# Two layout changes in a three-block transformer on one Trainium2 core: zero-padded queries for 64-feature attention heads, and the expert rows of U and V fetched in turns

## The chip, the cores and the metric

The kernel runs on one NeuronCore of one Trainium2 chip. Time is the device time of one execution in microseconds (us); "before" is the median of three executions. A profile is one further execution, recorded by the hardware profiler, with its own time. TensorE runs at one of two clock levels, 1.2 or 2.4 GHz; the profile calls them 0.50 and 1.00 of full speed.

## The reference

All arithmetic is float32. Sequence length 512 (four tiles of 128 tokens), model width 1024. The program has three parts; the change touches the middle of the first one and two attentions of the second.

The expert layer picks, for each token and each of 8 heads, 16 of 16,384 experts, and needs a row of 1,024 numbers of a table U and one of a table V for each:

```python
s = einsum('thpc,hpnc->thpn', q, keys)
v1, i1 = top_k(s[:, :, 0], 16);  v2, i2 = top_k(s[:, :, 1], 16)
cand = v1[..., :, None] + v2[..., None, :]            # 256 pairs a head
sc, pos = top_k(cand, 16);  idx = take_along_axis(cidx, pos)
gate = softmax(sc)
act = gelu(einsum('td,thkd->thk', xb, u_tab[idx]))    # one dot product per chosen row of U
out = einsum('thk,thkd->td', gate * act, v_tab[idx])  # weighted sum of the chosen rows of V
```

Two attentions have heads of 64 features. The differential attention has 4 heads with two query/key pairs each, `softmax(q1 k1 * scale + bias) - lam * softmax(q2 k2 * scale + bias)`, causal, with values of 128 features. The dilated attention has 12 heads in three groups, values of 64 features. A third one (called MLA here) has 8 heads of 96 features and values of 64 features; it is not changed.

## The kernel before

The work is a row of stages, one after the other, each a block in which every engine has its own list of instructions and waits on semaphores. All orders are written by hand.

**The expert stage** (function `experts`, L1443 to L1692) handles 4 tiles of 128 tokens; each token has 128 slots (8 heads x 16), so a tile needs 128 gathers from U and 128 from V. One gather fetches one row of 4 KB for each of 128 tokens (512 KB). It runs in eight passes: U rows of tile 0, V rows of tile 0, U rows of tile 1, and so on. All share one ring `ring` of 16 slots (`row_ring` in the profile). A pass is a loop of 8 turns of 16 slots.

- GpSimd (POOL) starts every gather, with an indirect DMA (L1502), whose row numbers are read from SBUF. Because a loop's turn has a run-time number, POOL first copies 8 row numbers to a fixed place (`idx_now`, L1495), waits, and reads them once with a one-element sum (`gatekeeper`, L1499), for each half turn of 8 gathers.
- VectorE (DVE) in a U pass forms one dot product per gather (`dot_rows`, L1523). In a V pass it adds slots 3, 7, 11 and 15 of each turn into x itself (`add_row`, L1534), and between them makes the choice of one head of the next tile (`Choice.sides`, `pairs`, `names`). In a loop the choice needs copies of its own (`scores_now`, `choice_gatekeeper`).
- ScalarE (ACT) applies the GELU to all 128 dot products at the end of a U pass (L1639), and in a V pass builds for each of the other 12 slots a diagonal matrix of the coefficients (`diag`, L1647).
- TensorE (PE) multiplies that diagonal with the V row and sums in PSUM (L1688); two products of 512 columns for a slot, each seen as two records in the profile. It has nothing to do in a U pass.

At the end each tile is taken from PSUM (`take`), normed and scaled (`mean`, `norm`).

**The attentions** share the function `attend` (L1783). A unit is one head and one tile of 128 queries. Its scores (L1804) are one product, keys as the moving operand; DVE masks them and finds the minimum (L1835), ACT takes the exponential (L1854), PE transposes (L1812), DVE copies (L1844), PE multiplies with the values (L1822). Two heads of 64 features lie in one tile, in partitions 0 to 63 and 64 to 127, so that a score product of `_diff` and `_dilated` reads only 64 partitions:

```python
r = slice(s_ * HS, (s_ + 1) * HS)
units.append(Unit(dqT[r, h, i * P:(i + 1) * P], dkT[r, h, 0:w], bias[:, h, S - w:S], ...
```

Ahead of `attend` both functions have a short block in which DVE makes bias tables; that of `_dilated` also waits for a transfer of tables.

Of the kernel before, what the change touches and what calls it, by code (L numbers as in the profile page):

```python
# [17 lines left out]
U32 = mybir.dt.uint32  # L18
ALU = mybir.AluOpType
# [1220 lines left out]
RING = 16  # L1240


class Choice:
# [3 lines left out]
    STEPS = 28  # L1247

    def __init__(self, dve, sb, scores, idx, gate, iota):
        self.dve, self.scores, self.idx, self.gate, self.iota = dve, scores, idx, gate, iota  # L1250
        self.mine = sb("scores_now", [P, 2, NKEYS])
# [12 lines left out]
        self.gatekeeper = sb("choice_gatekeeper", [P, 1])  # L1264

    def let_through(self):

        self.dve.tensor_copy(self.gatekeeper[:], self.iota[:, 0:1])

    def top16(self, done, values, rest, n, out, index):  # L1270

        dve = self.dve
        self.let_through()
# [3 lines left out]
        self.let_through()  # L1277
# [4 lines left out]
        self.let_through()  # L1282
# [3 lines left out]
        self.let_through()  # L1286
# [4 lines left out]
    def sides(self, done, t, h):  # L1291

        done(self.dve.tensor_copy(self.mine[:].rearrange("p a n -> p (a n)"),
                                  self.scores[:, t, bass.ds(h * (2 * NKEYS), 2 * NKEYS)]))
        done.wait()
        self.top16(done, self.mine, self.left, 2, self.top, self.topi)

    def pairs(self, done, t, h):
# [9 lines left out]
    def names(self, done, t, h, picked):  # L1308

        dve = self.dve  # L1310
        done(dve.tensor_scalar(self.gate[:, t, bass.ds(h * TOPK, TOPK)], self.best[:, 0, :], self.best[:, 0, 0:1], None,
# [21 lines left out]
        dve.tensor_copy(self.idx[:, t, bass.ds(h * TOPK, TOPK)], self.chosen[:, 0, :]).then_inc(picked, 1)  # L1333


def expert_scores(nc, chip, A, parts, scores, idx, gate, iota, ring, w, load):
# [5 lines left out]
    with ExitStack() as ctx:  # L1342
# [4 lines left out]
        with stage(nc, "keys_in", "iota_ready", "large", "small", "q_done", "q_out", "s_done", "s_out", "picked",  # L1347
# [7 lines left out]
            with nc.Block() as block:  # L1355
# [67 lines left out]
                @block.vector  # L1423
                def _(dve):
                    choice = Choice(dve, sb, scores, idx, gate, iota)
                    dve.wait_ge(iota_ready, 1)
                    for h in range(PH - 1):
                        dve.wait_ge(s_out, 2 * h + 2)
                        done = Steps(dve, v_step, h * Choice.STEPS)
                        choice.sides(done, 0, h)  # L1430
                        choice.pairs(done, 0, h)
                        choice.names(done, 0, h, picked)
                    dve.wait_ge(picked, PH - 1)


PASSES = tuple((kind, t) for t in range(TT) for kind in "uv")
TURNS = SLOTS // RING
HALF = RING // 2
ADDED = (3, 7, 11, 15)
MULTIPLIED = tuple(s for s in range(RING) if s not in ADDED)  # L1440


def experts(nc, chip, A, h2, scores, idx, gate, iota):  # L1443
# [6 lines left out]

    with ExitStack() as ctx:
        sb = lambda name, shape, dt=F32: ctx.enter_context(buffer(nc, name, shape, dt))
        ring = sb("row_ring", [P, RING, D])
        now = sb("idx_now", [P, RING], U32)
        dots = sb("dots_now", [P, RING])
        dot = sb("dots", [P, TT, SLOTS])
        coef = sb("coef", [P, TT, SLOTS])
        diag = sb("diag", [P, RING, P])
        zero = sb("zero", [P, P])
        sums = sb("gate_sum", [P, PH])  # L1460
        gatekeeper = sb("gatekeeper", [P, 1], U32)
        gain = sb("norm_f_gain", [P, D])
        junk = sb("norm_f_squares", [P, D])
        st = sb("norm_f_stats", [P, 4, TT])
        with stage(nc, *[f"row{i}" for i in range(RING)], "picked", "v_step", "idx_now_ready", "u_used",
                   "v_multiplied", "v_added", "dots_kept", "exped", "gelu_done", "coef_ready", "diag_ready", "zeroed",
                   "summed", "x_taken", "gain_in", "squared", "mean_ready", "rooted") as \
                (*row, picked, v_step, idx_ready, u_used, v_multiplied, v_added, dots_kept, exped, gelu_done,
                 coef_ready, diag_ready, zeroed, summed, x_taken, gain_in, squared, mean_ready, rooted):

            users = {"u": ((u_used, RING),), "v": ((v_multiplied, len(MULTIPLIED)), (v_added, len(ADDED)))}

            with nc.Block() as block:
                @block.sync
                def _(sp):
                    sp.dma_start(gain[:], A["norm_f_row"].partition_broadcast(P)).then_inc(gain_in, 16)

                @block.gpsimd
                def _(pool):
                    def turn(n, i, first=False):  # L1480
                        kind, t = PASSES[n]
                        for half in range(2):
                            lo = half * HALF
                            if not first:
                                for used, per in users[kind]:
                                    pool.wait_ge(used, i * per + (t * TURNS * per - per + (half + 1) * per // 2))
                            if n:
                                for used, per in users["v" if kind == "u" else "u"]:
                                    turns = TURNS * (t if kind == "u" else t + 1)
                                    pool.wait_ge(used, turns * per - per + (half + 1) * per // 2)  # L1490
                            if n == 0 and half == 0 and not first:
                                pool.wait_ge(picked, 1)
                            if n and kind == "u" and half == 0:
                                pool.wait_ge(picked, i + (t * PH - PH + 2))
# [1225 lines left out]
```

## Time and profile before

| | us |
|---|---|
| median of 3 executions | 3927.98 (3922.9 to 3945.14) |
| the profiled execution | 3941.99, of which its span is 3940.3 |
| expert stage, first gather to last scaling | 705.6 to 2317.8 |
| MLA, differential, dilated attention: first to last score product | 39.9, 80.4, 80.1 |
| a gather from issue to landing (median of U, of V) | 6.0, 6.2 |
| at the end of the expert stage: take, square, ACT table load, scaling | 1.22, 1.04, 1.28, 1.28 |

In the rows below, a line number is that of the kernel; `a<-b,c` is output and inputs; `x512` counts instructions. "Idle before" is the time for which the engine stood still just ahead of instructions of that group, with what ended it; "issue" means that it waited for nothing that the profile shows. A row of windows is: the stretch and its length; the busy time (and number of instructions) of PE, PE's weight loads, DVE, ACT and POOL; PE's clock as a share of 2.4 GHz; the busy share of the DMA engines; GB/s.

### The profile page before, as it was taken

The numbers are of one execution on the slowest core, as the hardware profiler recorded it, in microseconds if no ns is written. First come the engines' busy times: TensorE is split into PE (matmuls) and PEld (weight loads), VectorE is DVE, ScalarE is ACT, GpSimd is POOL, SyncE is SP. The second block draws the span as 40 slices with busy tenths as digits, with TensorE's granted clock in tenths as the row PEclk, the third lists the DMA queues.
The fourth block names the chain that finished last, engine by engine and source line by source line (L and its number), as shares of the span: only waits on it lengthen the run. The fifth ranks groups of instructions, "written<-read, shape, count | busy, mean of one in ns | idle before, by whom it ended". The sixth has DMA issues, their size and how long they took to land. (4 is left out here: it accounts for less than half of the span.)

```text
span 3940.3 us, 47276 instructions
## 1 busy us (share of the span) xinstructions
PE 2667.3 (68%) x17008; PEld 1920.5 (49%) x17008; DVE 2106.8 (53%) x4150; ACT 903.5 (23%) x1558; POOL 1457.5 (37%) x1417
## 2 busy tenths in 40 slices
PE   7789869005930593049403977977999799659998
PEld 6479858002310231013101446556887687547876
DVE  4644446776677667766765232544553313554543
ACT  3333222001200120012001222423332312433322
POOL 0333003688788878887888730000000000000000
PEclk9889979557965796569756988868999897569999
DMA  3220021789998999899989952002222221012222
GB/s 120 84 69 20 14 96 60 251 308 337 371 333 315 340 371 325 300 322 376 343 296 336 381 204 71 1 16 90 97 96 74 66 79 35 25 54 96 96 77 88
DMA packets 188286, 692.80 MB, mean 176 GB/s; under 512 B 21168, under 2 KB 21424, under 8 KB 182256
## 3 DMA queue, kind: packets, MB, share of 16 engines
q0 software_dynamic: 147456, 536.94, 37.5%
q1 hardware_dynamic: 40688, 153.85, 11.5%
q8 instruction: 104, 1.70, 0.2%
q14 instruction: 38, 0.31, 0.0%
HBM read 681.24 MB, written 9.47 MB: 175 GB/s over the span
## 5 line engine op out<-in xcount | busy, mean ns | idle before, releaser
L1688 PE MATMUL ps<-row_ring,diag 128*128 128x512 f32 x1536 | 690.5, 605 | 900.2 <-ACT diag L1647 877.5
L1688 PEld LDWEIGHTS ps<-row_ring,diag 128*128 128x128 f32 x1536 | 286.4, 192 | 1305.1 <-ACT diag L1647 901.9
L1523 DVE CUSTOM_DVE_ANT_0 row_ring<-row_ring,h 128x1024 f32<-128x1024 f32 x512 | 627.0, 1227 | 228.5 <-DMA row_ring<-in_peer_u_dram,idx_now 217.9
L1502 POOL DMA_INDIRECT row_ring<-in_peer_u_dram,idx_now x512 | 635.6, 1241 | 146.1 <-issue 137.0
L1190 POOL TENSOR_TENSOR x_res<-x_res,post_normed 128x1024 f32<-128x1024 f32 x8 | 18.6, 2347 | 1612.4 <-DVE post_normed L1177 1612.4
L1502 POOL DMA_INDIRECT row_ring<-in_peer_v_dram,idx_now x512 | 532.9, 1041 | 145.8 <-issue 136.8
L1534 DVE SCALAR_TENSOR_TENSOR x_res<-row_ring,coef,x_res 128x1024 f32<-128x1024 f32 x128 | 165.0, 1289 | 316.8 <-DMA row_ring<-in_peer_v_dram,idx_now 316.8
L164 PE MATMUL ps<-h_parts,up_parts 128*128 128x512 f32 x704 | 276.3, 392 | 14.6 <-DVE up_parts L176 14.6
L165 PE MATMUL ps<-h_parts,up_parts 128*128 128x512 f32 x704 | 275.8, 392 | 0.0
L166 PE MATMUL ps<-h_parts,up_parts 128*128 128x512 f32 x704 | 275.7, 392 | 0.0
L1647 ACT ACTIVATE diag<-ident,coef 128x128 f32<-128x128 f32 x384 | 149.4, 400 | 486.8 <-PE ps L1688 481.6
L176 DVE TENSOR_TENSOR stream_w_parts<-row_ring,stream_w_parts 128x1024 fp32r<-128x1024 f32 (+1 forms) x80 | 96.7, 1211 | 299.3 <-ACT stream_w_parts L171 299.3
L164 PE MATMUL ps<-stream_w_parts,stream_x_parts 128*128 128x512 f32 x512 | 204.6, 400 | 30.0 <-DVE stream_x_parts L176 30.0
L164 PE MATMUL ps<-h_parts,w_parts 128*128 128x512 f32 x496 | 198.1, 399 | 22.9 <-DVE w_parts L176 16.3
L176 DVE TENSOR_TENSOR up_parts<-up_ring,up_parts 128x2048 fp32r<-128x2048 f32 x44 | 100.7, 2292 | 206.6 <-ACT up_parts L171 206.6
L165 PE MATMUL ps<-stream_w_parts,stream_x_parts 128*128 128x512 f32 x512 | 203.3, 397 | 0.0
L166 PE MATMUL ps<-stream_w_parts,stream_x_parts 128*128 128x512 f32 x512 | 202.8, 396 | 0.0
L1639 ACT ACTIVATE coef<-dots 128x128 f32<-128x128 f32 x4 | 1.2, 309 | 869.5 <-DVE dots L1526 869.5
L165 PE MATMUL ps<-h_parts,w_parts 128*128 128x512 f32 x496 | 196.8, 397 | 0.0
L166 PE MATMUL ps<-h_parts,w_parts 128*128 128x512 f32 x496 | 196.0, 395 | 0.0
L171 ACT ACTIVATE stream_w_parts<-row_ring 128x1024 fp32r<-128x1024 f32 (+1 forms) x80 | 83.6, 1047 | 319.3 <-PE ps L166 303.3
L164 PEld LDWEIGHTS ps<-h_parts,up_parts 128*128 128x128 f32 x704 | 133.5, 190 | 43.0 <-DVE up_parts L176 15.1
(456 smaller groups left out, 5116.9 us busy)
## 6 DMA issues: line engine op xcount, KB each, us to landing
up_ring<-in_ffn_w_up_dram SPq DMA_DIRECT2D x44, 1024.0 KB, 4.9
row_ring<-in_ffn_w_down_dram SPq DMA_DIRECT2D x44, 512.0 KB, 3.5
w_ring<-in_w_in_dram SPq DMA_DIRECT2D x20, 512.0 KB, 3.5
w_ring<-in_peer_wq_dram SPq DMA_DIRECT2D x16, 512.0 KB, 3.5
row_ring<-in_peer_u_dram,idx_now POOLq DMA_INDIRECT x512, 6.0
row_ring<-in_peer_v_dram,idx_now POOLq DMA_INDIRECT x512, 6.2
w_ring<-in_od_w_qk_dram SPq DMA_DIRECT2D x16, 512.0 KB, 3.6
fed<-rwkv_scratch SPq DMA_DIRECT2D x8, 768.0 KB, 5.0
```

Of the source, the lines that this page charges most:

```text
L164: pe.matmul(out, a[0], b[0], start=start, stop=False, skip_group_check=skip)
L165: pe.matmul(out, a[0], b[1], start=False, stop=False, skip_group_check=skip)
L166: return pe.matmul(out, a[1], b[0], start=False, stop=stop, skip_group_check=skip)
L171: return act.activation(parts[0], src, ACT.Copy)
L176: return dve.tensor_tensor(parts[1], src, parts[0].bitcast(F32), ALU.subtract)
L1190: pool.tensor_tensor(chip.x[:, t, :], chip.x[:, t, :], y[:, t, :], ALU.add).then_inc(added, 1)
L1502: pool.indirect_dma_start(ring[:, s, :], None, A["peer_u"] if kind == "u" else A["peer_v"], bass.IndirectOffsetOnAxis(ap=now[:, s:s + 1], ...
L1523: dve.tensor_tensor_reduce(ring[:, s, :], ring[:, s, :], h2[:, t, :], 1.0, 0.0, ALU.mult, ALU.add, dots[:, s:s + 1]).then_inc(u_used, 1)
L1534: dve.scalar_tensor_tensor(out=chip.x[:, t, :], in0=ring[:, s, :], scalar=coef[:, t, bass.ds(i * RING + s, 1)], in1=chip.x[:, t, :], op0=A ...
L1639: act.activation(coef[:, t, :], dot[:, t, :], ACT.Gelu).then_inc(gelu_done, 1)
L1647: act.activation(diag[:, s, :], chip.ident[:], ACT.Copy, scale=coef[:, t, bass.ds(i * RING + s, 1)]).then_inc(diag_ready, 1)
L1688: last = pe.matmul(chip.ps[:, bank + b2, :], diag[:, s, :], ring[:, s, b2 * 512:(b2 + 1) * 512], start=False, stop=False, skip_group_check ...
```

## The change

**Experts.** The loops are written out. Gathers alternate, U row of a slot, then its V row, in a ring of 12 pairs. Row numbers are read where the choice left them, so the copies and the gatekeepers go. Every gather waits for the user of its place 12 slots back. The work goes in groups of 4 slots: four dot products, GELU of four, weights of four, four diagonals (8 buffers). All 512 slots go through TensorE (`ADDED = None`), none through `add_row`. A piece of the choice stands behind the dot products of three groups of four.

```diff
-RING = 16
-ADDED = (3, 7, 11, 15)
+ROWS = 12
+GROUP = 4
+DIAGS = 8
+ADDED = None
...
-        ring = sb("row_ring", [P, RING, D])
+        ring = sb("row_ring", [P, ROWS, 2, D])
...
-                            pool.tensor_copy(now[:, lo:lo + HALF], idx[:, t, bass.ds(i * RING + lo, HALF)]) \
-                                .then_inc(idx_ready, 1)
...
-                            pool.tensor_tensor(gatekeeper[:], now[:, lo:lo + 1], now[:, lo:lo + 1],
-                                               ALU.add).then_inc(idx_ready, 1)
-                            for s in range(lo, lo + HALF):
-                                pool.indirect_dma_start(
-                                    ring[:, s, :], None, A["peer_u"] if kind == "u" else A["peer_v"],
...
+                    for n in range(NS):
+                        t, s, r = n // SLOTS, n % SLOTS, n % ROWS
...
+                        at = bass.IndirectOffsetOnAxis(ap=idx[:, t, s:s + 1], axis=0)
+                        if n >= ROWS:
+                            pool.wait_ge(dotted, n - ROWS + 1)
+                        pool.indirect_dma_start(ring[:, r, 0, :], None, A["peer_u"], at).then_inc(u_row[r], 16)
+                        if n >= ROWS:
...
+                                pool.wait_ge(v_multiplied, multiplied_before(n - ROWS) + 1)
+                        pool.indirect_dma_start(ring[:, r, 1, :], None, A["peer_v"], at).then_inc(v_row[r], 16)
...
+                    for G in range(NS // GROUP):
+                        t, part = G * GROUP // SLOTS, G % (SLOTS // GROUP)
+                        if part == 0:
+                            gates(t)
+                        for n in range(G * GROUP, (G + 1) * GROUP):
+                            dot(n)
+                        h, piece = divmod(part, TOPK // GROUP)
+                        if t + 1 < TT:
+                            if piece == 0:
+                                choice.sides(done, t + 1, h)
+                            elif piece == 1:
+                                choice.pairs(done)
+                            elif piece == 2:
+                                choice.names(done, t + 1, h, picked)
...
+                        weigh(G)
```

**Attentions.** `_diff` and `_dilated` lay the queries out anew, in `alone`: a copy in which a head's queries stand in their own 64 partitions and zeros in the other 64. A score product then reads 128 partitions of keys. POOL writes the zeros and ACT the copies, in the block that makes the bias tables. `_dilated` gets the same lines with `ND // 2` in place of `DH`.

```diff
+        alone = sb("diff_q_alone", [P, 2, DH, S])
...
+                    pool.memset(alone[HS:P, 0], 0.0).then_inc(emptied, 1)
+                    pool.memset(alone[0:HS, 1], 0.0).then_inc(emptied, 1)
...
+                        act.activation(alone[r, s_], dqT[r], ACT.Copy).then_inc(filled, 1)
...
-                    units.append(Unit(dqT[r, h, i * P:(i + 1) * P], dkT[r, h, 0:w], bias[:, h, S - w:S],
+                    units.append(Unit(alone[:, s_, h, i * P:(i + 1) * P], dkT[:, h, 0:w], bias[:, h, S - w:S],
```

POOL's list in the expert stage, before, in the loop of one U pass (REGISTER_ALU and ISA are register and semaphore work):

```order
230 L1495 ISA
231 L1495 COPY idx_now<-expert_idx 128x8
232 L1498 ISA
233 L1499 TENSOR_TENSOR gatekeeper<-idx_now 128x1
234 L1502 DMA row_ring<-in_peer_u_dram,idx_now 128x1024 x8
235 L1495 ISA
236 L1495 COPY idx_now<-expert_idx 128x8
237 L1498 REGISTER_ALU
238 L1499 TENSOR_TENSOR gatekeeper<-idx_now 128x1
239 L1502 DMA row_ring<-in_peer_u_dram,idx_now 128x1024 x8
```

The same place in the changed program; its 1,024 gathers stand like this, with nothing between them.

```order
155 L1476 DMA row_ring<-in_peer_v_dram,expert_idx 128x1024
156 L1470 DMA row_ring<-in_peer_u_dram,expert_idx 128x1024
157 L1476 DMA row_ring<-in_peer_v_dram,expert_idx 128x1024
158 L1470 DMA row_ring<-in_peer_u_dram,expert_idx 128x1024
159 L1476 DMA row_ring<-in_peer_v_dram,expert_idx 128x1024
```

Sixteen gathers of one table with two copies and two sums have become a U and a V gather in turn.

DVE's list in the changed expert stage, tile 0, from the third dot product of a group on (a dot product is two rows, the product and the read of its accumulator):

```order
655 L1486 ISA row_ring,dots<-row_ring,h_9 128x1024
656 L1486 ISA dots 128x1
657 L1486 ISA row_ring,dots<-row_ring,h_9 128x1024
658 L1486 ISA dots 128x1
659 L1284 CAST top_index_f<-top_index 128x32
660 L1287 TENSOR_TENSOR cand<-top 128x256
661 L1263 MAX best<-cand 128x8
662 L1266 MATCH_REPLACE cand_left<-best,cand 128x256
663 L1267 MAX_INDEX best_pos<-best,cand 128x8
664 L1270 MAX best<-cand_left 128x8
665 L1273 MAX_INDEX best_pos<-best,cand_left 128x8
666 L1512 TENSOR_TENSOR coef<-coef,expert_gate 128x4
```

Before, the dot products of a tile and the choice for the next tile were in different passes; now the choice stands between dot products, and the weights of four slots end each group.

## Rows read from the trace of the kernel before

**Rows 1.** Costliest groups, from the page: busy us, mean ns; idle us before.

```profile
L1688 PE MATMUL ps<-row_ring,diag 128*128 128x512 f32 x1536 | 690.5, 605 | 900.2 <-ACT diag L1647 877.5
L1523 DVE CUSTOM_DVE_ANT_0 row_ring<-row_ring,h 128x1024 f32<-128x1024 f32 x512 | 627.0, 1227 | 228.5 <-DMA row_ring<-in_peer_u_dram,idx_now 217.9
L1534 DVE SCALAR_TENSOR_TENSOR x_res<-row_ring,coef,x_res 128x1024 f32<-128x1024 f32 x128 | 165.0, 1289 | 316.8 <-DMA row_ring<-in_peer_v_dram,idx_now 316.8
```

**Rows 2.** The same for POOL alone, shapes kept apart.

```profile
L1502 POOL DMA_INDIRECT row_ring<-in_peer_u_dram,idx_now x512 | 635.6, 1241 | 146.1 <-issue 137.0
L1502 POOL DMA_INDIRECT row_ring<-in_peer_v_dram,idx_now x512 | 532.9, 1041 | 145.8 <-issue 136.8
L1499 POOL TENSOR_TENSOR gatekeeper<-idx_now 128x1 uint32<-128x1 uint32 x128 | 68.2, 533 | 10.4
L1495 POOL COPY idx_now<-expert_idx 128x8 uint32 x124 | 57.3, 462 | 0.4
```

**Rows 3.** Line 1502: duration ns min/median/max, first and last start us.

```profile
L1502 POOL DMA_INDIRECT row_ring<-in_peer_u_dram,idx_now x512: 933/1049/2032, 705.6 to 2121.0; - x171
L1502 POOL DMA_INDIRECT row_ring<-in_peer_v_dram,idx_now x512: 933/937/2042, 926.3 to 2301.8; - x171
```

**Rows 4.** Timeline around 1860 us (V pass of tile 2): start us, duration us.

```profile
1860.76 1.29 DVE L1534 SCALAR_TENSOR_TENSOR x_res<-row_ring,coef,x_res 128x1024 f32<-128x1024 f32 x1 [1.99 <-DMA row_ring<-in_peer_v_dram,idx_now]
1860.87 2.03 POOL L1502 DMA_INDIRECT row_ring<-in_peer_v_dram,idx_now  x1
```

**Rows 5.** Windows: whole expert stage, end of a V pass, start of one.

```profile
705.60:2317.80 1612.20, 705.77 (x1568) 292.38 (x1566) 1045.90 (x2363) 168.80 (x414) 1294.85 (x1278) 0.72 0.92 333
1025.00:1110.00 85.00, 80.84 (x183) 33.40 (x182) 55.94 (x198) 15.56 (x37) 67.31 (x77) 1.00 0.99 380
926.00:936.00 10.00, 4.13 (x5) 1.85 (x6) 3.86 (x11) 4.13 (x14) 7.72 (x9) 0.50 0.79 261
```

**Rows 6.** Timeline at the end of the expert stage.

```profile
2301.76 0.93 POOL L1502 DMA_INDIRECT row_ring<-in_peer_v_dram,idx_now  x1 [0.30 <-issue]
...
2304.45 5.41 PE L1688 MATMUL ps<-row_ring,diag 128*128 128x512 f32 x12 [0.54 <-DMA row_ring<-in_peer_v_dram,idx_now]
...
2316.53 1.28 DVE L1570 SCALAR_TENSOR_TENSOR x_res<-x_res,norm_f_stats,norm_f_gain 128x1024 f32<-128x1024 f32 x1
```

**Rows 7.** Line 1804, score products of dilated, MLA and differential attention, as Rows 3.

```profile
L1804 PE MATMUL ps<-od_qk x96: 414/599/793, 3312.2 to 3392.6; 64*128 64x128 f32 x72, 64*128 64x256 f32 x24
...
L1804 PE MATMUL ps<-mla_kT,mla_qT x64: 273/460/648, 2492.5 to 2532.7; 96*128 96x128 f32 x16, 96*128 96x256 f32 x16, 96*128 96x384 f32 x16, 96*128 96x512 f32 x16
...
L1804 PE MATMUL ps<-dkT,dqT x64: 417/710/1219, 2544.7 to 2625.5; 64*128 64x128 f32 x16, 64*128 64x256 f32 x16, 64*128 64x384 f32 x16, 64*128 64x512 f32 x16
```

**Rows 8.** Windows: MLA attention, differential attention, dilated attention.

```profile
2465.00:2540.00 75.00, 70.97 (x363) 46.19 (x361) 47.94 (x130) 38.13 (x96) 0.00 (x0) 1.00 0.00 1
2580.00:2616.00 36.00, 36.00 (x102) 21.82 (x102) 10.66 (x28) 7.65 (x20) 0.00 (x0) 0.51 0.00 0
3340.00:3370.00 30.00, 30.00 (x102) 22.48 (x101) 10.95 (x52) 9.39 (x35) 0.00 (x0) 0.50 0.00 1
```

**Rows 9.** PE timeline: two score products of MLA's widest units, two of differential's.

```profile
2530.07 1.08 PE L1804 MATMUL ps<-mla_kT,mla_qT 96*128 96x512 f32 x2
2532.26 1.08 PE L1804 MATMUL ps<-mla_kT,mla_qT 96*128 96x512 f32 x2
...
2617.36 1.12 PE L1804 MATMUL ps<-dkT,dqT 64*128 64x512 f32 x2
...
2619.89 0.69 PE L1804 MATMUL ps<-dkT,dqT 64*128 64x512 f32 x1
```

**Rows 10.** Nearest row to the new preparations, and DVE's bias tables in both attentions.

```profile
L171 ACT ACTIVATE up_parts<-up_ring 128x2048 fp32r<-128x2048 f32 x44 | 84.1, 1916 | 200.5 <-PE ps L166 196.6 <-PEq L196 3.9
2542.76 1.43 DVE L2107 TENSOR_SCALAR diff_bias<-ev_tables 128x512 f32<-128x512 f32 x4 [0.54 <-PEq L2081]
3309.74 0.90 DVE L2219 TENSOR_SCALAR dil_near_bias<-dil_tables 128x256 f32<-128x256 f32 x4 [4.72 <-DMA dil_tables<-in_tables_dram]
```

More of the change, by code:

```diff
@@ L1291, in sides, with pairs @@
     def sides(self, done, t, h):
[L1293 to L1298, printed above, removed]
+        mine = self.scores[:, t, h * 2 * NKEYS:(h + 1) * 2 * NKEYS].rearrange("p (a n) -> p a n", n=NKEYS)
+        self.top16(done, mine, self.left, 2, self.top, self.topi)
+    def pairs(self, done):
         dve = self.dve
@@ L1426, in _ @@
                     dve.wait_ge(iota_ready, 1)
+                    done = Steps(dve, v_step)
                     for h in range(PH - 1):
                         dve.wait_ge(s_out, 2 * h + 2)
[L1429 removed]
                         choice.sides(done, 0, h)
[L1431 removed]
+                        choice.pairs(done)
                         choice.names(done, 0, h, picked)
                     dve.wait_ge(picked, PH - 1)
[L1436 removed]
@@ L1538, in weights, with dot @@
-                    def weights(t):
-                        done = Steps(dve, v_step, steps)
+                    done = Steps(dve, v_step)
+                    def dot(n):
+                        r = n % ROWS
+                        dve.wait_ge(u_row[r], 16 * (n // ROWS + 1))
+                        dve.tensor_tensor_reduce(ring[:, r, 0, :], ring[:, r, 0, :], h2[:, n // SLOTS, :], 1.0, 0.0,
+                                                 ALU.mult, ALU.add, dots[:, n:n + 1]).then_inc(dotted, 1)
@@ L1628, in root @@
                         act.activation(st[:, 2, t:t + 1], st[:, 1, t:t + 1], ACT.Sqrt).then_inc(rooted, 1)
-                    for n, (kind, t) in enumerate(PASSES):
-                        if kind == "u" and t >= 2:
-                            square(t - 2)
-                            if t >= 3:
-                                root(t - 3)
-                        if kind == "u":
+                    for G in range(NS // GROUP):
+                        t, part = G * GROUP // SLOTS, G % (SLOTS // GROUP)
+                        if part == 0:
@@ new lines, in _ @@
+                        if t and part == 10:
+                            root(t - 1)
+                        at = slice(G * GROUP, (G + 1) * GROUP)
+                        act.wait_ge(dotted, at.stop)
+                        act.activation(coef[:, at], dots[:, at], ACT.Gelu).then_inc(gelu_done, 1)
+                        act.wait_ge(coef_ready, G + 1)
+                        for n in range(at.start, at.stop):
+                            if n % GROUP == ADDED:
+                                continue
+                            m = multiplied_before(n)
+                            if m >= DIAGS:
+                                act.wait_ge(v_multiplied, m - DIAGS + 1)
+                            act.activation(diag[:, m % DIAGS, :], chip.ident[:], ACT.Copy,
+                                           scale=coef[:, n:n + 1]).then_inc(diag_ready, 1)
@@ L2205, in _dilated, with _ @@
         scale = HS ** -0.5
-        with stage(nc, "loaded", "biased") as (loaded, biased):
+        alone = sb("dil_q_alone", [P, 2, ND // 2, S])
+        with stage(nc, "loaded", "biased", "emptied", "filled") as (loaded, biased, emptied, filled):
             with nc.Block() as block:
+                @block.gpsimd
+                def _(pool):
+                    pool.memset(alone[HS:P, 0], 0.0).then_inc(emptied, 1)
+                    pool.memset(alone[0:HS, 1], 0.0).then_inc(emptied, 1)
+                    pool.wait_ge(emptied, 2)
+                @block.scalar
+                def _(act):
+                    for s_ in range(2):
+                        r = slice(s_ * HS, (s_ + 1) * HS)
+                        act.activation(alone[r, s_], qk[r, 0:ND // 2, :], ACT.Copy).then_inc(filled, 1)
+                    act.wait_ge(filled, 2)
                 @block.sync
```

242 lines of the change are left out of this document (75 added, 167 removed).

## The prediction

> **What bounds the kernel now.** I read the costliest groups first [rows 1], then POOL alone [rows 2], then windows and timelines of the two places that the change touches. The expert stage is 1612 us of 3940 (705.6 to 2317.8) [rows 5, 6]. In it PE is busy for 706 us, DVE for 1046 and POOL for 1295 [rows 5]. POOL is the only engine whose idle time is "issue": it waits for nobody [rows 2]. Its list adds up to the stage: gathers 635.6 + 532.9, idle ahead of them 291.9, 128 copies and 128 gatekeepers about 127 with 10.8 idle, together 1598 us, against 1596.2 us from the first gather to the last [rows 2, 3]. So POOL's list sets the end, and only what shortens it pays. PE and DVE wait for rows.
>
> The reader is to see a second thing in POOL's rows. A gather takes 933 ns at least, but 1241 on average in U passes and 1041 in V passes, with a maximum of 2.04 us [rows 2, 3]. The timeline shows where the rest comes from: at 1860.76 DVE starts a 1.29 us sum with two SBUF inputs, at 1860.87 POOL starts a gather, and it takes 2.03 us, just the 1.18 us left of DVE's instruction and the usual 0.93 less a little [rows 4]. A gather that starts in a long DVE instruction waits for its end.
>
> The attentions are bound by PE: in the windows it is busy all the time, 36.0 of 36 and 30.0 of 30 us, but at 0.50 of full speed [rows 8]. MLA, with the same number of units and the same widths as differential, runs at 1.00 and takes 39.9 us instead of 80.4 [rows 7, 8].
>
> **The change, experts.**
> 1. Copies and gatekeepers go: 68.2 + 58.6 busy (the row of 124 and four more of the kind) + 10.8 idle = -138 us [rows 2]. The first gather after a gatekeeper had no idle time; now each of 1,024 has 0.305: +20 us against the 291.9 [rows 2, 6].
> 2. Collisions. In a U pass a dot product of 1.227 us meets each gather (about 1.7 us a gather with the copies): 72% of the time taken, 306 ns added. In a V pass a sum of 1.289 meets every fourth gather (about 1.4 us each): 23%, 108 ns. Both give 430 to 470 ns for a full share. Now one dot product meets two gathers: share 1.227 / 2.86 = 43%, so 190 ns, and 20 ns for the two-input steps of the choice: a mean gather of 1.145 us, a period of 1.45, and 1,024 of them 1485 us. Against 1596 that is -111. The bounds: 1.546 (as in U passes, 1583 us) and DMA engines without a pause. They did 380 GB/s for 85 us at a share of 0.99 [rows 5]; 536.9 MB at that rate are 1413 us.
> 3. Waits. Each gather carries one. The nearest rows are the gatekeepers, each with a wait and 10.4 / 128 = 0.08 us idle [rows 2]. I take nothing, as a wait long fulfilled; the upper bound is +83 us.
> 4. DVE: 627 us of dot products, the old 1046 less 165 of sums, plus 128 small products: under 950 of 1485 us, covered. The wait for a GELU at a group's end is covered by the same slack.
> 5. PE gets 512 slots instead of 384: 4 records of 0.43 to 0.45 us each [rows 6], 1.8 us of the 2.9 us that a pair of gathers takes. At 1.2 GHz it would be 3.4 us, see the rivals. The ring holds 12 pairs, 35 us; from a U gather to the last product of its group I count 3 x 2.9 + 6.2 (landing) + 1.3 + 1 + 7.2 = 24 us: covered.
> 6. The end. Now: last gather 2301.76, stage end 2317.8, 16.0 us [rows 6]. Then: U row landed 4.8 us after the last V gather starts, dot product 1.3, GELU, weights and diagonal 1.2, four slots 6.9, then take 1.22, square 1.04, a table load 1.28, scaling 1.28 and the small steps and waits between them, 6.3 by my estimate: 20.5. +4.5 us.
>
> Sum: 1485 + 20.5 - 1612 = -107 us, and -1 for the leaner choice ahead of the stage.
>
> **The change, attentions.** A product's time goes by columns, which stay. What can move is the clock. At the full level differential takes MLA's 39.9 us, times 2.53 / 2.19 for its wider values (the distance of two widest units, each at full clock) = 46 [rows 7, 9]. The clock comes up late after an idle stretch: ten us at the head of a V pass are all at 0.50 [rows 5]; 8 us more at half rate cost 4. So 50 against 80.4: -30. Dilated: 80.1 / 2 + 4 = 44, so -36. Preparing: ACT's copies of 64x2048 cost 2 x 1.9 us by the nearest row, with nothing beside them but the 1.43 us of bias tables: +2.4 [rows 10]. In dilated 64x3072 twice is 5.7 us, hidden behind 4.72 us of waiting for the tables and 2 us of bias [rows 10]; without that cover it would be +3.7. POOL's zeros lie beside. Sum: -64.
>
> At this place rule and rows part. Rows: PE busy at 94% with 96-partition products has the upper level, PE busy at 100% with 64-partition products the lower one, in both attentions [rows 8]; by that the change brings -64. The Trainium skill (TensorE: Matmul & The Clock Gate, What's actually happening) has the throttle released by how busy PE has been lately. By it alone an engine already busy all the time gains nothing from padding, and the sum here would be +2.4; rows 8 speak against that reading, but don't show zeros.
>
> Likewise for the gathers: the Trainium skill (DMA: Bandwidth & Descriptors, Where 436 GB/s comes from) gives about 358 GB/s for a core's HBM side. By it the gathers would need 1500 us instead of my 1485, total 15 us worse; the window with 380 GB/s [rows 5] doesn't agree, and goes.
>
> **Sum.** -107 - 1 - 64 = -172: 3942 becomes 3770. The profiled execution lies 14 us above the median of the runs, 3928; on that scale 3756.
>
> **Rivals**, on the scale of the median:
> - A, forecast: 3756. 0.60.
> - B, collisions stay as in U passes, because DVE, behind with its dot products after each piece of choice, runs them back to back: 1583 + 20.5, saves 9: 3928 - 9 - 64 - 1 = 3854. For it: a gather that was held leads to a landing in step with the next hold. Against: DVE has a third of its time free. 0.12.
> - C, the clock stays low in both attentions (zeros don't count, or the clock goes by busy time alone): 3928 - 108 + 2 = 3822. 0.14.
> - D, gathers and dot products fall in step and miss each other: DMA bound, 1413 + 20.5, -179: 3684. 0.06.
> - E, slower: PE stays at 1.2 GHz in the experts, since its work comes in bursts of four slots with gaps of 4 us. A slot then takes 3.4 us, 512 of them 1761, +20: stage +169, total 3928 + 169 - 65 = 4032. It decides from 3.25 us a slot on. Against: in V passes PE reached 1.00 soon after steady work began; busy all the time it would do so here. 0.05.
> - F, slower too: a fulfilled wait on each gather costs more than 0.17 us (172 / 1,024); at 0.3 the total is 4063. 0.03.
>
> The change could also not do what it says if the ring of 12 pairs ran full; that is E.
>
> **Numbers.** A's own range is 3715 to 3815 (a collision share of 330 to 550 ns, waits, a warm-up of 4 to 16 us). Adding C and most of B on top, and a part of D below, 3695 to 3860 holds 8 in 10. Faster by over 0.5% (20 us, about what a measurement of this kernel can tell from no change): 0.91; slower: 0.08; within: 0.01.
>
> **What would show it.** Expert stage from first gather to last scaling about 1505 us; gather mean 1.145 us, no idle time on POOL but issue of 0.30; DVE busy under 950; PE's mean clock well above 0.72. Score products of differential and dilated spread over about 50 and 44 us, windows at 1.00 from 10 us on; PE's first score product of differential 2.4 us later after its block starts. Wrong would be: POOL waiting for `v_multiplied` or `dotted` (E), means of 1.24 (B), 0.50 in the attentions (C), longer idle time ahead of each gather (F).

## The result, and the profile after

The changed kernel takes 3685 us (median of 4 runs, 3677 to 3689) against 3927 of the kernel before (3923 to 3945), a ratio of 0.937 with an interval of 0.934 to 0.941. The forecast was 3756 with a range of 3695 to 3860: the prediction was wrong, 10 us outside its range and on the fast side. The profiled span fell from 3940.3 to 3685.6 us.

The page of the changed kernel, its costliest groups (busy us, mean ns; idle us before) and the GB/s of 40 slices of the span:

```profile
GB/s 122 47 122 21 4 69 92 145 376 378 370 374 381 386 365 377 380 370 370 372 409 407 396 82 48 1 52 97 102 70 101 58 85 27 27 81 102 91 80 85
...
L1612 PE MATMUL ps<-row_ring,diag 128*128 128x512 f32 x2048 | 1034.7, 666 | 399.3 <-ACT diag L1597 399.1
...
L1486 DVE CUSTOM_DVE_ANT_0 row_ring<-row_ring,h 128x1024 f32<-128x1024 f32 x512 | 623.9, 1225 | 519.1 <-DMA row_ring<-in_peer_u_dram,expert_idx 518.4
L1476 POOL DMA_INDIRECT row_ring<-in_peer_v_dram,expert_idx x512 | 568.2, 1110 | 156.1 <-issue 139.7
L1470 POOL DMA_INDIRECT row_ring<-in_peer_u_dram,expert_idx x512 | 529.6, 1034 | 176.7 <-issue 155.8
```

These answer to [rows 1, 2]. POOL's list holds gathers alone now, 1,024 of 1.072 us on average where 1.145 was forecast; the idle time ahead of them is still about 0.305 us of issue each. The rate is 365 to 386 GB/s for three tiles and 407 to 409 in the fourth, beside which no choice is made.

Gathers by table (duration ns min/median/max, first and last start), and what POOL waited for ahead of them (us, times):

```profile
L1470 POOL DMA_INDIRECT row_ring<-in_peer_u_dram,expert_idx x512: 933/938/1992, 702.8 to 2110.4; - x171
L1476 POOL DMA_INDIRECT row_ring<-in_peer_v_dram,expert_idx x512: 933/944/1987, 704.3 to 2111.7; - x171
...
  issue: 295.5, 969
...
  PE ps L1612: 16.5, 54
```

The 54 gathers that the view puts down to a wait for PE sat idle 0.306 us each, as the others do (0.312 us is the longest idle time ahead of any gather but the first): the new waits cost nothing. Windows (columns as in [rows 5]), first the whole stage, then differential and dilated attention, head and body:

```profile
702.80:2134.00 1431.20, 1034.72 (x2048) 429.59 (x2048) 862.59 (x2103) 216.27 (x674) 1097.86 (x1024) 0.87 0.98 376
...
2365.00:2375.00 10.00, 9.93 (x53) 8.97 (x54) 5.85 (x32) 5.92 (x23) 0.00 (x0) 0.69 0.01 2
2375.00:2410.00 35.00, 35.00 (x233) 27.87 (x233) 22.58 (x64) 18.18 (x50) 0.00 (x0) 1.00 0.01 1
3090.00:3100.00 10.00, 6.78 (x31) 6.26 (x32) 5.71 (x31) 5.41 (x16) 0.67 (x1) 0.59 0.00 0
3100.00:3140.00 40.00, 39.80 (x246) 36.59 (x244) 24.07 (x124) 23.66 (x87) 0.00 (x0) 1.00 0.00 1
```

Behind a head at 0.69 and 0.59 of it, both attentions now run at the full clock, 2.4 GHz, where [rows 8] had 0.50, and the score products' spread (first and last start) answers to [rows 7]:

```profile
L1726 PE MATMUL ps<-od_qk,dil_q_alone x96: 379/421/550, 3093.0 to 3138.3; 128*128 128x128 f32 x72, 128*128 128x256 f32 x24
...
L1726 PE MATMUL ps<-mla_kT,mla_qT x64: 273/460/648, 2309.3 to 2349.6; 96*128 96x128 f32 x16, 96*128 96x256 f32 x16, 96*128 96x384 f32 x16, 96*128 96x512 f32 x16
...
L1726 PE MATMUL ps<-dkT,diff_q_alone x64: 274/486/595, 2364.8 to 2407.0; 128*128 128x128 f32 x16, 128*128 128x256 f32 x16, 128*128 128x384 f32 x16, 128*128 128x512 f32 x16
```

That is 42.2 us for differential (80.8 before by [rows 7]), 45.3 for dilated (80.4), and 40.3 for MLA (40.2). The table of times ahead of the prediction is 0.3 to 0.4 us lower for each of the three. The end of the expert stage:

```profile
2111.68 0.94 POOL L1476 DMA_INDIRECT row_ring<-in_peer_v_dram,expert_idx  x1 [0.30 <-issue]
...
2126.38 1.22 DVE L1519 TENSOR_TENSOR x_res<-x_res,ps 128x1024 f32<-128x1024 f32 x1 [7.72 <-PE ps L1612]
...
2130.53 1.28 DVE L1531 SCALAR_TENSOR_TENSOR x_res<-x_res,norm_f_stats,hT 128x1024 f32<-128x1024 f32 x1
```

The stage runs from 702.8 to 2131.8: 1429 us, 183 less than before, where 107 less was forecast. It begins 3 us earlier, and what comes behind it is 69 us shorter. So of the 255 us of span, the surprise lies in the expert stage, in the mean gather.

### The profile page after: what moved, and what is told of

Its sections match the earlier page's. It is cut to its first block and busy times, and to the rows that moved or that the text cites. A ratio compares the mean times of both kernels' runs of the same rounds, so it can differ in the third digit from the quotient of the medians.

```text
span 3685.6 us, 45629 instructions
## 1 busy us (share of the span) xinstructions
PE 2925.0 (79%) x17488; PEld 2019.2 (55%) x17488; DVE 1919.9 (52%) x3825; ACT 958.4 (26%) x1819; POOL 1269.4 (34%) x1165
## 5 line engine op out<-in xcount | busy, mean ns | idle before, releaser
L1612 PE MATMUL ps<-row_ring,diag 128*128 128x512 f32 x2048 | 1034.7, 666 | 399.3 <-ACT diag L1597 399.1
L1612 PEld LDWEIGHTS ps<-row_ring,diag 128*128 128x128 f32 x2048 | 429.6, 215 | 1003.8 <-issue 1003.6
L1476 POOL DMA_INDIRECT row_ring<-in_peer_v_dram,expert_idx x512 | 568.2, 1110 | 156.1 <-issue 139.7
L1470 POOL DMA_INDIRECT row_ring<-in_peer_u_dram,expert_idx x512 | 529.6, 1034 | 176.7 <-issue 155.8
L1589 ACT ACTIVATE coef<-dots 128x4 f32<-128x4 f32 x128 | 26.3, 205 | 967.2 <-DVE dots L1486 967.2
L1597 ACT ACTIVATE diag<-ident,coef 128x128 f32<-128x128 f32 x512 | 163.6, 390 | 229.5 <-DVE coef L1512 229.5
L164 PEld LDWEIGHTS ps<-h_parts,up_parts 128*128 128x128 f32 x704 | 133.3, 189 | 43.8 <-DVE up_parts L176 15.8
L165 PEld LDWEIGHTS ps<-h_parts,up_parts 128*128 128x128 f32 x704 | 133.3, 189 | 27.8
```

Of the source, the lines that this page charges most:

```text
L164: pe.matmul(out, a[0], b[0], start=start, stop=False, skip_group_check=skip)
L165: pe.matmul(out, a[0], b[1], start=False, stop=False, skip_group_check=skip)
L1470: pool.indirect_dma_start(ring[:, r, 0, :], None, A["peer_u"], at).then_inc(u_row[r], 16)
L1476: pool.indirect_dma_start(ring[:, r, 1, :], None, A["peer_v"], at).then_inc(v_row[r], 16)
L1589: act.activation(coef[:, at], dots[:, at], ACT.Gelu).then_inc(gelu_done, 1)
L1597: act.activation(diag[:, m % DIAGS, :], chip.ident[:], ACT.Copy, scale=coef[:, n:n + 1]).then_inc(diag_ready, 1)
```

## The experiments

Times are medians; where no interval is given there was one run, beside runs of the kernel before.

**1 and 2. The two parts apart.** One kernel is the one before with the queries laid out with zeros (the attention lines of the diff), the other the changed kernel without them:

```diff
-                    units.append(Unit(dqT[r, h, i * P:(i + 1) * P], dkT[r, h, 0:w], bias[:, h, S - w:S],
+                    units.append(Unit(alone[:, s_, h, i * P:(i + 1) * P], dkT[:, h, 0:w], bias[:, h, S - w:S],
```

> The kernel before with the padded queries alone. By the two profiles the parts add up: all that lies outside the expert stage became 69 us shorter (254.7 us of span less 186 us up to the end of the expert stage), so 3927 - 69 = 3858 us, ratio 0.982; expert stage 1612 us as before. Rival: part of the 69 us came from the expert stage ending with TensorE in another clock state; then the attentions give under 60 us. Differential's score products 42 us from first to last, dilated's 45.

> The changed kernel with the 64-partition score products of before. If the parts are independent: 3685 + 69 = 3754 us, ratio 0.956, expert stage 1429 us, mean gather 1.07 us; the attentions at 0.50 for 70 to 90 us each again.

Measured: attentions alone 3870.4, ratio 0.983 (0.979 to 0.988); experts alone 3757.8, ratio 0.955 (0.951 to 0.960). The product of the two is 0.939, the full change 0.937: the parts add. The gathers' mean is 1.144 us without the new expert stage and 1.068 with it. The attentions are worth what was forecast within their interval; the excess is in the experts. With the attentions alone the time is 12 us over the 3858 expected: what lies behind the expert stage is 74 us shorter, but the stage itself, which is not changed there, takes 1625 us in its profile instead of 1612.

**3. Without the choice.** Tiles 1 to 3 gather by tile 0's row numbers, and their weights come from other numbers; the choice for these tiles is left out.

```diff
-                        at = bass.IndirectOffsetOnAxis(ap=idx[:, t, s:s + 1], axis=0)
+                        at = bass.IndirectOffsetOnAxis(ap=idx[:, 0, s:s + 1], axis=0)
...
-                        if t + 1 < TT:
-                            if piece == 0:
-                                choice.sides(done, t + 1, h)
```

> The changed kernel without the choice for tiles 1 to 3: they use the row numbers of tile 0, and weights made from other numbers. Theory T (phase): a dot product starts when its U row lands, a fixed 6.3 us after its gather, which with a pair every 2.56 us falls just behind the start of a V gather, so that only the last tenths of it hold the next gather; the choice is what throws dot products out of this step, by a backlog. Then all four tiles look like tile 3 of the changed kernel: mean gather 1.01 us, period 1.32, first to last gather 1350 us instead of 1409. Theory S (share): what is added goes with the share of time in dot products (43 to 46%), which the choice does not alter; only the two-input steps of the choice, about 20 ns a gather, go: mean 1.05, 1389 us.

Measured: 3598.1 us, mean gather 0.988, a period of 1.293 us. POOL in it:

```profile
L1470 POOL DMA_INDIRECT row_ring<-in_peer_u_dram,expert_idx x512 | 518.8, 1013 | 176.5 <-issue 155.6 <-SPq L1456 20.9
L1476 POOL DMA_INDIRECT row_ring<-in_peer_v_dram,expert_idx x512 | 493.4, 964 | 156.0 <-issue 147.8 <-PE ps L1605 8.2
```

So the choice, some 180 us of DVE's work and nothing on POOL's list, costs 87 us. The share of DVE's time alone (S) doesn't give that; the numbers of T (1.01 and 1.32) are nearer. The changed kernel says the same from inside: its mean gather is 1.086 to 1.103 us in the three tiles beside which the choice is made and 0.999 in the fourth. The run also fetches the same rows again for tiles 1 to 3, which it doesn't separate.

**4. Dot products later.** An operation with one input, over 384 numbers, ahead of each dot product.

```diff
+                        dve.max(idle[:, n % 8, :], h2[:, n // SLOTS, 0:384])
```

> Ahead of each dot product, behind its wait for the row, DVE finds the eight largest of 384 numbers, an instruction with one input of about 0.55 us that held no gather in either trace; nothing else is changed. Theory T: the dot product starts 0.55 us later against the gathers, so in tile 3 each U gather meets 0.7 us of it instead of 0.1: mean gather in tile 3 at least 1.15 us instead of 1.013, the stage 60 to 200 us longer. Theory S: share and length of dot products are the same, gathers stay at 1.07 on average and 1.01 in tile 3, stage within 15 us of 1429 (DVE has 570 us free, the new instruction takes 280).

Measured: 3689.8 us, mean gather 1.076. POOL in it:

```profile
L1471 POOL DMA_INDIRECT row_ring<-in_peer_u_dram,expert_idx x512 | 554.9, 1084 | 176.5 <-issue 155.6 <-SPq L1457 20.9
L1477 POOL DMA_INDIRECT row_ring<-in_peer_v_dram,expert_idx x512 | 546.7, 1068 | 156.0 <-issue 131.6 <-PE ps L1614 24.4
```

The sum did not move, though every dot product starts 0.55 us later against the row's landing, but its parts did: V gathers went from 1.110 to 1.068 us and U gathers from 1.034 to 1.084. T as I had it is refuted: the shift changes which gather of a slot is held, and not what all of them pay. The run shows a second thing. 275 gathers start in the new instruction, which has one input in SBUF, with more than 0.13 us of it left; they take 0.94 us, as if nothing ran. So it isn't any work of DVE that holds a gather.

**5. Dot products in halves.**

```diff
+                        for k in range(2):
+                            c = slice(k * 512, (k + 1) * 512)
+                            dve.tensor_tensor_reduce(ring[:, r, 0, c], ring[:, r, 0, c], h2[:, n // SLOTS, c], 1.0, 0.0,
+                                                     ALU.mult, ALU.add, halves[:, k, n:n + 1]).then_inc(dotted, 1)
...
+                        dve.tensor_tensor(dots[:, g], halves[:, 0, g], halves[:, 1, g], ALU.add).then_inc(joined, 1)
```

> Each dot product in two instructions of 512 columns (partial sums joined by a small addition for each group of four). DVE's share with two SBUF inputs stays, but a gather is held for the rest of one instruction at most, now 0.6 us instead of 1.2. If holding for the rest of the running instruction is the mechanism, the added time per gather falls from 139 to about 70 to 90 ns: stage 50 to 70 us shorter, 3625 us. If the gather instead waits until DVE pauses, nothing is gained or the 0.1 us of overhead for each dot product is lost: 3685 to 3700.

Measured: 3608.8 us (3607.8 to 3611.7), ratio to the kernel before 0.919 (0.917 to 0.921): 77 us less than the changed kernel, though DVE has more to do: in windows over the stage it is busy 925.5 us against 862.6. Its page, DVE and POOL:

```profile
L1489 DVE CUSTOM_DVE_ANT_0 row_ring<-row_ring,h 128x512 f32<-128x512 f32 x1024 | 661.0, 688 | 374.4 <-DMA row_ring<-in_peer_u_dram,expert_idx 374.2
...
L1477 POOL DMA_INDIRECT row_ring<-in_peer_v_dram,expert_idx x512 | 518.7, 1013 | 156.2 <-issue 138.2
L1471 POOL DMA_INDIRECT row_ring<-in_peer_u_dram,expert_idx x512 | 498.5, 974 | 176.7 <-issue 146.1
```

DVE's work grew by 63 us and the gathers shrank by 81 us in sum (1,097.8 to 1,017.2): what a gather pays for is not how much DVE works, but how long the instruction still runs that it starts in. The trace of the changed kernel shows it gather by gather: 419 gathers start 0.04 us or more into a dot product with over 0.15 us of it left, and every one of them ends 0.805 to 0.820 us behind the dot product's end. As an undisturbed gather takes 0.937 us, one that starts with r us left pays r less 0.126 us, and nothing when r is smaller.

**6. The order U U V V.**

```diff
+                    for n0 in range(0, NS, 2):
+                        for kind in range(2):
+                            for n in (n0, n0 + 1):
```

> POOL's order U U V V instead of U V U V; DVE, ACT and PE have the same lists. Theory T: dot products come in pairs, at other distances from the gathers, so the mean gather moves by more than 30 ns, most likely up, to 1.12 to 1.2 in tile 3 too. Theory S: same share, mean 1.07, tile 3 at 1.01.

Measured: 3666.8 us, mean gather 1.054. That is 18 us less than the changed kernel, in a single run; T, which said worse, misses again.

**7. MLA over 64 rows.** Its score products read 64 of their 96 partitions; the other features are left out of them.

```diff
-            units.append(Unit(qT[:, h, i * P:(i + 1) * P], kT[:, h, 0:w], tables[:, MASK, S - w:S],
+            units.append(Unit(qT[0:64, h, i * P:(i + 1) * P], kT[0:64, h, 0:w], tables[:, MASK, S - w:S],
```

> The changed kernel, with MLA's score products over 64 of their 96 partitions (the last 32 features are left out). Their number, columns and order are the same. If the granted clock follows how many partitions these products use: MLA falls to 0.50 as differential did before, its score products take 70 to 80 us instead of 40. If it follows how busy TensorE is: 40 us, clock 1.00.

Measured: 3730.5 us; MLA's score products spread over 84.5 us instead of 40.3. The window in them:

```profile
2320.00:2380.00 60.00, 60.00 (x179) 38.57 (x178) 19.04 (x52) 13.81 (x39) 0.00 (x0) 0.50 0.00 1
...
L1726 PE MATMUL ps<-mla_kT,mla_qT x64: 272/818/1219, 2304.7 to 2389.2; 64*128 64x128 f32 x16, 64*128 64x256 f32 x16, 64*128 64x384 f32 x16, 64*128 64x512 f32 x16
```

PE is busy all of the 60 us and has 1.2 GHz. In the changed kernel, with 96 rows, MLA has the upper level:

```profile
2320.00:2350.00 30.00, 30.00 (x192) 23.05 (x191) 18.90 (x54) 14.13 (x38) 0.00 (x0) 1.00 0.00 1
```

So the number of rows moves the level, in both directions: 64 to 128 raised it in the change, 96 to 64 lowers it here, from 1.00 as these products began to 0.50 from 2308.5 us on, with PE busy. It is not the whole rule. In the kernel before, the last 10 us of differential's score products, over 64 rows like the rest, had 1.00 again:

```profile
2620.00:2626.00 6.00, 6.00 (x30) 3.50 (x30) 2.60 (x6) 1.70 (x5) 0.00 (x0) 1.00 0.00 0
```

What lifted it there, no run isolates.

**8. The copies back.** The copy of 8 row numbers and the one-element sum behind it (a pair, from here on), ahead of every 8 gathers.

```diff
+                        if n % 4 == 0:
+                            done(pool.tensor_copy(now[:, 0:8], idx[:, t, s // 8 * 8:s // 8 * 8 + 8]))
+                            done.wait()
+                            done(pool.tensor_tensor(keeper[:], now[:, 0:1], now[:, 0:1], ALU.add))
+                            done.wait()
```

> The changed kernel with a copy of 8 row numbers and a one-element sum on POOL ahead of every 8 gathers, each waited for, as the loops had them (their results are not used). Prediction's step 1 puts their price at 138 us less 20 for the idle time that the gather behind them saves: stage +118 us. If half of that price was being held by dot products in U passes, it is less now: by the uncontended copies at 1860 us of the trace before (0.33 us beyond a gather's usual gap for 8 gathers) 128 x 0.33 = 42 us at least.

Measured: 3863.4 us, 178 more than the changed kernel. POOL in it:

```profile
L1478 POOL DMA_INDIRECT row_ring<-in_peer_u_dram,expert_idx x468 | 550.7, 1177 | 165.2 <-issue 107.1 <-POOL gatekeeper L1473 58.2
L1484 POOL DMA_INDIRECT row_ring<-in_peer_v_dram,expert_idx x468 | 524.3, 1120 | 145.4 <-issue 126.5 <-PE ps L1620 19.0
L1471 POOL COPY idx_now<-expert_idx 128x8 uint32<-128x8 uint32 x118 | 32.9, 278 | 20.6 <-POOLq L72 20.1
L1473 POOL TENSOR_TENSOR gatekeeper<-idx_now 128x1 uint32<-128x1 uint32 x117 | 28.0, 239 | 9.5
```

This view ends at 2160 us, before the stage does. Over all of it the pairs are 66 us busy and 35 us of added idle time, 101 in all. The other 73 us are in the gathers, whose mean rises to 1.143 us; in the kernel before it is 1.141. The timeline shows one pair (start, duration; gathers, pair and dot products):

```profile
1182.46 0.20 POOL L1471 COPY idx_now<-expert_idx 128x8 uint32<-128x8 uint32 x1
1182.74 0.19 POOL L1473 TENSOR_TENSOR gatekeeper<-idx_now 128x1 uint32<-128x1 uint32 x1
1182.95 1.22 DVE L1494 CUSTOM_DVE_ANT_0 row_ring<-row_ring,h 128x1024 f32<-128x1024 f32 x1 [1.30 <-DMA row_ring<-in_peer_u_dram,expert_idx]
1183.44 1.59 POOL L1478 DMA_INDIRECT row_ring<-in_peer_u_dram,expert_idx  x1 [0.51 <-POOL gatekeeper L1473]
```

The gather behind the pair starts 0.49 us into a dot product (1182.95 to 1184.17). It is held for the remaining 0.73 us and then takes 0.86 more, 1.59 in all; [rows 4] read the same way. Over the whole trace 131 gathers have a pair or another gap ahead of them, and they take 482 ns each over the usual 937. Two things are in that mean. Of the 128 behind a pair, 46 take 0.04 us more, hardly ever with a dot product in their way: so much costs the pair itself. The other 82 are held, at 0.74 us each.

**9. The copies with dot products in halves.** The edits of 5 and 8 together.

> The kernel of the split dot products with the copy of eight numbers and the one-element sum put back on POOL ahead of every eight gathers. In the changed kernel these cost 176 us where the first step of the prediction had 118 for them. Theory of the after-effect: the part above 118 is the first gather behind the pair, which starts just as a VectorE instruction has ended and meets the next dot product at its start (482 ns added to each such gather). With dot products in halves of some 0.69 us the gather behind the pair can lose at most about half of that, so the pairs cost 130 to 150 us: 3740 to 3760 us, mean gather 1.02 to 1.05 us. Rival, the pairs have a fixed price whatever VectorE runs (more semaphores and issue time than was counted): 176 us again, 3785 us, mean gather about 1.06 us.

Measured: 3729.4 us, 121 more than with halves alone, mean gather 1.011 us against 0.993. The pairs' own price is as before, about 105 us; their after-effect fell from 73 to 18 us, and a gather behind a pair takes 72 ns over 937 instead of 482. The price of the same pairs on POOL depends on the length of DVE's instructions. The theory's reason is only a part of it: a hold behind a pair became shorter, 0.32 us instead of 0.74, but above all fewer are held, 14 of 128 instead of 82. Why so few, no run isolates. The total came out below the 130 us that the theory gave at least, and far from the rival's 176.

**10. Halves and U U V V.**

> The kernel of the split dot products with POOL's gathers in the order U U V V, a candidate for the fastest version. Theory that the rest of the time above 0.94 us of a gather is still time held by VectorE: the order took 18 us from the changed kernel, and here it takes 5 to 15 us: 3594 to 3604 us, mean gather 0.98 us. Rival, the DMA queues have become the bound (their share reads 1.00 at 397 GB/s with split dot products, and with the choice left out too): 3605 to 3612 us, no change.

Measured: 3602.5 us (3601.6 to 3608.4), ratio 0.918 (0.916 to 0.921), mean gather 0.990: 6 us from halves alone at intervals that overlap, so undecided between the two. It has the lowest median of all kernels that leave nothing out.

## Why the prediction was wrong, by its own steps

**Step 2, collisions, is the step that failed.** It had a mean gather of 1.145 us; it is 1.072, and 1,024 × 0.073 is 75 us of the 76 by which the stage came out shorter than forecast. The mechanism was right: a gather waits for the end of the long two-input instruction it starts in (experiment 5). The forecast of how many meet one was right too: 43% were forecast, and 454 of 1,024, 44%, start in a dot product with over 0.08 us of it left (61 more start in its last 0.08 us and pay nothing). What one of them loses was not. I took 430 to 470 ns from the loops before; it is 300.

A part of that price belonged to the copies of step 1. In the kernel before, the 128 gathers behind a pair take 564 ns each over 937: 72 us of the 209 us of all gathers. 72 of them are held, at 0.97 us each, and the rest pay 0.05 us. They sit in the means of [rows 2] from which I derived the price. Without them the U passes have 268 ns a gather and the V passes 37, by the same shares of 72% and 23% some 370 and 160 ns for a full share. With 370 the working of step 2 gives a mean of 1.11 us, by this estimate 30 to 35 of the 75 us. Experiment 8 shows it from the other side: put the pairs back, and the mean is 1.143.

The rest lies in where gathers start in a dot product. By the 0.126 us of experiment 5, starts spread evenly over 1.225 us would pay 0.49 us in the mean (an estimate: 1.10 squared, halved, over 1.225), close to the 430 to 470 that I took. In the changed kernel they are not spread evenly: of the 515 that start in a dot product, 313 do so in its last 0.4 us. What puts them there stays open. Two things are shown: without the choice 478 of 507 start in the last 0.4 us (experiment 3), and a fixed delay from the row's landing doesn't set the price (experiment 4).

One thing that the traces do show is how holds follow each other. A held gather is let go at the end of a dot product. It then takes 0.81 us and the next one starts 0.305 later, 1.12 in all. If the next dot product followed at once, its 0.08 + 1.23 us would be nearly over by then, and 0.19 us left cost 0.06. Only a dot product that begins later can hold the next gather for long, as it does the second here, which starts 0.31 us into one begun at 1182.27 (the changed kernel, POOL, and DVE's dot products):

```profile
1180.25 1.22 DVE L1486 CUSTOM_DVE_ANT_0 row_ring<-row_ring,h 128x1024 f32<-128x1024 f32 x1
1180.93 1.34 POOL L1470 DMA_INDIRECT row_ring<-in_peer_u_dram,expert_idx  x1 [0.30 <-issue]
1182.27 1.22 DVE L1486 CUSTOM_DVE_ANT_0 row_ring<-row_ring,h 128x1024 f32<-128x1024 f32 x1 [0.80 <-DMA row_ring<-in_peer_u_dram,expert_idx]
1182.58 1.73 POOL L1476 DMA_INDIRECT row_ring<-in_peer_v_dram,expert_idx  x1 [0.30 <-issue]
1184.61 0.94 POOL L1470 DMA_INDIRECT row_ring<-in_peer_u_dram,expert_idx  x1 [0.30 <-issue]
1185.85 1.02 POOL L1476 DMA_INDIRECT row_ring<-in_peer_v_dram,expert_idx  x1 [0.31 <-issue]
1187.18 0.94 POOL L1470 DMA_INDIRECT row_ring<-in_peer_u_dram,expert_idx  x1 [0.30 <-issue]
```

After the two the stream runs nearly free. In the table, "over" is the share of gathers that take more than 30 ns over 937, which behind a pair they do without a hold too:

| gathers | over | added, mean ns |
|---|---|---|
| before, behind a pair: 128 | 100% | 564 |
| before, right behind one that is over: 399 | 44% | 216 |
| before, right behind one that is not: 497 | 28% | 102 |
| changed, right behind one that is over: 441 | 12% | 37 |
| changed, right behind one that is not: 582 | 66% | 210 |
| copies back, behind a pair or gap: 131 | 98% | 482 |
| copies back, right behind one that is over: 360 | 15% | 59 |
| halves and copies, behind a pair or gap: 131 | 98% | 72 |

That holds follow each other rarely in the changed kernel is shown. It doesn't explain the lower price, since a held gather behind a free one also pays only some 0.3 us, and how 44% before became 12% was not split into its causes.

**Step 1**, the copies, held: −138 and +20 were forecast, and POOL's rows show the 137.6 us gone and idle time ahead of the gathers of 311.9 us instead of 291.9. Putting the pairs back cost 101 us directly and 73 through the gathers. The 101 is less than 118 because copy and sum take 278 and 239 ns there instead of 462 and 533: in the kernel before half of the copies start in a long DVE instruction and take 0.72 us, the others 0.20.

Together the single edits say where the expert stage's gain comes from. The kernel with only the attentions changed takes 3870 us, the one with all changes but the pairs put back 3863 (one run). So with the pairs in place the turns of U and V, the ring of 12 and all sums on PE are worth some 7 us, less than the spread of the runs; nearly all of the gain comes with the pairs, by their own time and by the holds behind them.

**Steps 3, 4 and 6** held: waits cost nothing, DVE is busy 863 us (under 950 was said), and the end takes 20.1 us (20.5). **Step 5** held in that PE never bound, though its clock was not steady: 0.87 in the mean, with a slot taking 2.02 us of PE instead of the 1.8 forecast, and the 3.25 of rival E far off.

**The attentions**: MLA's distance at full clock carried over. Differential's score products spread over 42 us where 50 were forecast, and the term that was too large is the factor 2.53 / 2.19, 6 of the 8 us. I had put it down to the wider values. Two widest units of the changed kernel, at the same full clock (PE's timeline):

```profile
2399.95 1.02 PE L1726 MATMUL ps<-dkT,diff_q_alone 128*128 128x512 f32 x2
...
2402.14 1.02 PE L1726 MATMUL ps<-dkT,diff_q_alone 128*128 128x512 f32 x2
```

Their distance is 2.19 us, as MLA's in [rows 9], with the same wide values. So the 0.34 us more of [rows 9] went with the products over 64 rows. How, no run isolates. Dilated took 45 (44). Differential begins 15.2 us behind MLA's last score product instead of 12.0, so its preparation cost 3.2 us (2.4). What lies behind the expert stage became 69 us shorter (64). By the rule of the Trainium skill (TensorE: Matmul & The Clock Gate, What's actually happening), taken as busy time alone, padding gains nothing; experiment 7 shows that busy time alone does not decide here, 60.0 of 60 us busy at 0.50.

**Rival D** gave 3684, next to the measured time, but not by its mechanism: it took 380 GB/s to be what the DMA engines can do. The fourth tile ran at 407 to 409 GB/s, experiment 5 at 403 to 408. The 358 GB/s of the Trainium skill (DMA: Bandwidth & Descriptors, Where 436 GB/s comes from) do not agree with these rows either; its 436 is above all of them. Experiments 3, 5 and 10 all end at a period of 1.29 to 1.30 us, while 0.933 + 0.305 would be 1.24. The last 0.05 us are holds and not the DMA engines, though their share reads 1.00: in these three traces no gather but the first sat idle for more than 0.312 us, the 28 us put down to waits for free places in the ring in experiment 5 included, and 55 of the 58 us that its gathers take over 937 ns belong to the 424 that start in a dot product with over 0.126 us left.

## What to carry to other kernels

When one engine's stream is held by another's instructions, what one hold costs depends on where the stream starts in them: read added time separately for items behind a gap and items in a run before carrying a mean over to another order. An instruction in the stream costs its own time and the hold it moves the next item into: here 101 and 73 us. Where a long instruction on one engine holds short ones of another, cut it: halves took 77 us off this kernel at the price of 63 us more work on the other engine, which had the time.

## What the runs showed of the hardware

- POOL's indirect gather of 128 rows takes 0.933 us at least and 0.305 us between two; a wait already fulfilled adds nothing to that.
- Started in a DVE dot product with two SBUF inputs it is held to that instruction's end and needs 0.81 us from there (0.805 to 0.820 in 419 gathers of the changed kernel; 0.86 behind a pair, as in the timeline of experiment 8). An instruction with one SBUF input held none of 275 (experiment 4). POOL's copy of 8 numbers is held too: in the kernel before 0.72 us where it starts in such an instruction and 0.20 elsewhere.
- With float32 score products over 64 partitions PE had 0.50 while busy all the time, in both attentions before and in MLA of experiment 7, but for the last 10 us of differential at 1.00. Over 96 it had 1.00, and over 128, half of them zeros, too, behind a head at 0.69 and 0.59. MLA's score products spread over 84.5 us with 64 rows and 40.3 with 96.
- The gathers moved 407 to 409 GB/s on one core in slices of 92 us, with an average of 397 over 702.8 to 2060 us in experiment 5.
